# Eight-core hybrid decoder trunk: other places for the gates, masks and first units of the attention layer

## The chip, the cores and the metric

The kernel runs on 8 NeuronCores of one Trainium2 chip, each with one sequence of the batch. The metric is the device time of the slowest core in microseconds. Before the change it is 1769.53 us (median of 3 runs, 1767.97 to 1773.78).

## The reference

Two layers over a sequence of 2048 tokens with 1024 features. Layer 0 mixes tokens with a chunked gMLP, layer 1 with block-sparse attention (8 heads of 128; blocks of 256 keys); behind each comes a gated MLP with a causal convolution of width 3. The change lies in the attention:

```python
qkv = h @ w_qkv;  q, k = rope(q), rope(k)
k_mean = mean(k over each block of 256)
gate = q . k_mean;  gate = where(block is past, gate, -1e30)
sel = top_k(gate, 3)                        # 3 past blocks per query
out = softmax([scores of the selected blocks, masked causal scores of the own block]) @ v
h = h + out @ w_o
```

## The kernel before, in words

Five engines run written-out programs in order, tied by semaphores: TensorE (PE), VectorE (DVE), ScalarE (ACT), GpSimd (POOL), and SyncE (SP), which issues the DMAs of the mask rows. Weights come through four slots, issued by POOL.

**Units.** A head's queries, keys and values are made in 12 units, one per kind and token tile of 512 (`units`). A unit is 8 matmuls into a PSUM bank for q or k, 32 small ones for v. It is done in two chunks. A q or k unit is then rotated: ACT copies its halves crosswise into `r2` (lines 1127 and 1128), DVE multiplies the bank by the cosine into `r1` (1396), POOL multiplies `r2` by the sine (1579), and POOL (1586) or, for units 6 and later of head 0, DVE (1411) adds the two. `r1` and `r2` have two places each, so ACT's copy of a rotated unit waits for the sum of the rotated unit two before. Head 0's units run ahead of all attention, in the order `UNITS_FIRST`; those of head h+1 run in the steps of head h, in the order `UNITS` (`chunks_in`).

**Normalised input.** The attention layer's input is normalised by DVE in `dve_y` (1247), 8 instructions per token tile. The last token tile's 8 stand behind unit 0 of head 0. The units of that tile wait for the last of the 8.

**Steps.** A head has 20 steps, pairs (t, n) of query tile t and key block n with n < 2t+2, so steps 0 and 1 are of query tile 0, 2 to 5 of tile 1, 6 to 11 of tile 2 and 12 to 19 of tile 3. In step i PE does the scores of step i+2 (931), the chunks of the next head, the product of step i's probabilities with v (955), and then the extras. ACT does the exponential of step i+2 (1142). DVE does the normalising of a finished tile (1483, 1485), the masks of step i+1 (own block: 1459; selected blocks: 1470), the key sums (1400, 1404), the cosine products of units completed in this step, and the extras.

**Gate and flip.** These are extras. The gate multiplies q with the block means on PE (871). DVE adds the bias for past blocks (1433, `gm`), compares all pairs of blocks (1436, `cmpt`), counts (1439, `rank`), picks the first three (1441) and makes the row of limits `nm` (1444). The flip transposes `nm` on PE (881); DVE copies it into `mrow` (1450); SP writes it to DRAM and reads it back spread over all partitions, into `mrep2` with `mrep2d` for query tile 2 and into `mrep3` with `mrep3d` for tile 3. Query tile 2's masks wait for the former. For heads 1 to 7 the gate is in step 14 and the flip in step 18 of the head before. For head 0 the gate stands between the units and the first scores, and the flip in step 0.

**Banks.** Units, gates, flips and the turning of outputs (890) share PSUM banks by a fixed rotation (`bank_users`, `pe_take`): each waits for the reader of the bank's last user, a unit for the cosine product or the copy of v, a gate for `gm`, a flip for `mrow`. The first units also use the second score bank pair, so the scores of head 0's step 1 wait for units 10 and 11.

**Last head.** Head 7 has no next units; in their place PE does the output projection (903), whose sums DVE adds into `hT` (1492).

Of the kernel before, what the change touches and what calls it, by code (L numbers as in the profile page):

```python
# [133 lines left out]
NS = len(STEPS)  # L134

UNITS = [("k", 0), ("k", 1), ("k", 2), ("k", 3), ("q", 2), ("v", 0), ("q", 3), ("v", 1), ("q", 0), ("v", 2), ("q", 1), ("v", 3)]
UNITS_FIRST = [("k", 0), ("v", 0), ("k", 1), ("v", 1), ("k", 2), ("v", 2), ("q", 2), ("k", 3), ("q", 3), ("q", 0), ("q", 1), ("v", 3)]


def units(h):  # L140
    return UNITS_FIRST if h == 0 else UNITS


def place(h, kind, tt):
    return units(h).index((kind, tt))
# [29 lines left out]
def chunks_in(h, i):  # L175

    if h == 7:
        return []
    first = i + sum(STEPS[k][1] == 0 for k in range(i))
    return [first, first + 1] if STEPS[i][1] == 0 else [first]  # L180
# [8 lines left out]
def extras_in(h, i):  # L189

    x = []
    if i == 0 and h == 0:
        x.append(("flip", 0))
    if i == 1 and h not in (0, 4):
        x.append(("out", h - 1, 3))
    if i == (3 if h == 7 else 4):
        x.append(("out", h, 0))
    if i == (8 if h == 7 else 9):
        x.append(("out", h, 1))
    if i == (13 if h == 7 else 16):  # L200
        x.append(("out", h, 2))
    if h < 7 and i == 14:
        x.append(("gate", h + 1))
    if h < 7 and i == 18:
        x.append(("flip", h + 1))
    if h == 7 and i in (11, 17):
        x.append(("stat", (i - 11) // 6))
    if h == 7 and i in OUT_IN_LAST:
        tt, a, b = OUT_IN_LAST[i]
        x += [("wo", 1, tt, dc) for dc in range(a, b)]  # L210
    return x


def extras_behind(h):

    if h % 4 != 3:
        return []
    early = [("wo", 0, tt, dc) for tt in range(3) for dc in range(8)] if h == 3 else []
    late = [("wo", h // 4, 3, dc) for dc in range(8)]
    if h == 7:  # L220
        late.insert(2, ("stat", 2))
    return early + [("out", h, 3)] + late


def bank_users():

    order = [("unit", 0, u) for u in range(12)] + [("gate", 0)]
    for h in range(8):
        for i in range(NS):
            order += [("unit", h + 1, c // 2) for c in chunks_in(h, i) if c % 2 == 0]  # L230
            order += extras_in(h, i)
        order += extras_behind(h)
    bank, before, last = {}, {}, {}
    b = 1
    for user in order:
        if user[:2] == ("unit", 0):
            b = user[2] % 4
        else:
            b = user[2] % 2 if user[0] == "unit" else 1 - b % 2
        bank[user], before[user], last[b] = b, last.get(b), user  # L240
    return bank, before
# [17 lines left out]
def step_ahead(h, i, by):  # L259
    g = h * NS + i + by  # L260
    return (g // NS, g % NS) if g < 8 * NS else None
# [28 lines left out]
def build_nc():  # L290
# [127 lines left out]
    def sig(name, steps, by=1):  # L418
        return Signal(nc, name, steps, by)
# [84 lines left out]
    gate = sig("gate", [(h, w) for h in HEADS for w in ("gm", "cmp", "rank", "sel", "nm")])  # L504
# [71 lines left out]
    def bank_of(*user):  # L576
        return (a_bank + pb[2:4])[BANK[user]]
# [288 lines left out]
    def pe_gate(e, h):  # L866
        pe_take(e, "gate", h)
        e.wait_ge(km_ok.sem, km_ok.at[h])
        e.wait_ge(rope_ok.sem, rope_ok.at[h, place(h, "q", 3)])
        for a in range(8):  # L870
            mm = e.matmul(bank_of("gate", h)[:, a * 8:(a + 1) * 8], lhsT=qT[h % 2][:, (8 + a) * 128:(9 + a) * 128], rhs=kmb[:, :],
                          start=True, stop=True)
        mm.then_inc(gate_mm.sem, 1)
# [32 lines left out]
    def pe_extra(e, what, *at):  # L906
        if what == "stat":
            pe_take(e, "stat", *at)
            pe_stat_eight(e, at[0], bank_of("stat", at[0]))
        elif what == "gate":  # L910
            pe_gate(e, *at)
        elif what == "flip":
            pe_flip_mask(e, *at)
        elif what == "out":
            pe_turn_out(e, *at)
        else:
            pe_wo(e, *at)
# [41 lines left out]
    def pe_attn(e):  # L959
        for c in range(24):  # L960
            pe_chunk(e, 0, c)
            if c == 1:
                pe_stat(e, 1, 3, pb[4])
        pe_gate(e, 0)
        for i in range(AHEAD):
            pe_score(e, 0, i)
        for h in HEADS:
            for i in range(NS):
                ahead = step_ahead(h, i, AHEAD)
                if ahead:  # L970
                    pe_score(e, *ahead)
                for c in chunks_in(h, i):
                    pe_chunk(e, h + 1, c)
                if h < 7:
                    pe_pv(e, h, i)
                for extra in extras_in(h, i):
                    pe_extra(e, *extra)
                if h == 7:
                    pe_pv(e, h, i)
            for extra in extras_behind(h):  # L980
                pe_extra(e, *extra)
# [261 lines left out]
    def dve_y(e, g, p, a=0, b=8):  # L1243
        for c in range(a, min(b, by_vector(g, p))):
            if c == 0:
                e.wait_ge(rs_ok.sem, rs_ok.at[g, p])
            e.scalar_tensor_tensor(out=yT[:, c, cols(p)], in0=hT[:, c, cols(p)], scalar=gain(g, c), in1=rs_of(g, p),
                                   op0=ALU.mult, op1=ALU.mult).then_inc(y_ok.sem, 1)
# [165 lines left out]
    def dve_unit(e, h, u):  # L1414
        if h == 0 and u > 0 and u - 1 in rotated(h) and summed_by_vector(h, u - 1) and u not in rotated(h):
            dve_rope_sum(e, h, u - 1)
        if u in rotated(h):
            dve_rope(e, h, u)
            if h == 0 and u - 1 in rotated(h) and summed_by_vector(h, u - 1):
                dve_rope_sum(e, h, u - 1)  # L1420
        if h == 0:
            dve_key_sums_of(e, h, u)
# [6 lines left out]
    def dve_gates(e, h):  # L1429
        e.wait_ge(gate_mm.sem, gate_mm.at[h])  # L1430
        if h == 0:
            e.wait_ge(setup.sem, setup.at["negb"])
        e.tensor_tensor(out=gm[:, :, :], in0=bank_of("gate", h)[:, 0:64].rearrange("p (a b) -> p a b", a=8), in1=negb[:, :, :],
                        op=ALU.add).then_inc(gate.sem, 1)
        e.wait_ge(gate.sem, gate.at[h, "gm"])
        e.tensor_tensor(out=cmpt[:, :, :, :], in0=gm[:, :, :].unsqueeze(2).to_broadcast([128, 8, 8, 8]),
                        in1=gm[:, :, :].unsqueeze(3).to_broadcast([128, 8, 8, 8]), op=ALU.is_gt).then_inc(gate.sem, 1)
        e.wait_ge(gate.sem, gate.at[h, "cmp"])
        e.reduce_sum(out=rank[:, :, :], in_=cmpt[:, :, :, :], axis=AX.X).then_inc(gate.sem, 1)
        e.wait_ge(gate.sem, gate.at[h, "rank"])  # L1440
        e.scalar_tensor_tensor(out=rank[:, :, :], in0=rank[:, :, :], scalar=3.0, in1=elig[:, :, :], op0=ALU.is_lt,
                               op1=ALU.mult).then_inc(gate.sem, 1)
        e.wait_ge(gate.sem, gate.at[h, "sel"])
        e.tensor_scalar(out=nm[:, :, :], in0=rank[:, :, :], scalar1=BIG, scalar2=None, op0=ALU.mult).then_inc(gate.sem, 1)
# [60 lines left out]
    def dve_attn(e):  # L1505
        for u in range(12):
            dve_unit(e, 0, u)
            if u == 0:
                dve_y(e, 1, 3)
        dve_gates(e, 0)  # L1510
        dve_masks(e, 0, 0)
        for h in HEADS:
            for i in range(NS):
                done = bank_done_before(h, i)
                if done and not (h == 4 and i == 0):
                    dve_normalize(e, *done)
                after = step_ahead(h, i, 1)
                if after:
                    dve_masks(e, *after)
                for c in chunks_in(h, i - 1) if i > 0 else []:  # L1520
                    if c % 2 == 1:
                        dve_key_sums_of(e, h + 1, c // 2)
                for c in chunks_in(h, i):
                    if c % 2 == 1:
                        dve_unit(e, h + 1, c // 2)
                for extra in extras_in(h, i):
                    dve_extra(e, *extra)
            if h % 4 == 3:
                dve_normalize(e, h, 3, 1)
            for extra in extras_behind(h):  # L1530
                dve_extra(e, *extra)
        dve_y(e, 3, 2)
        dve_y(e, 3, 3)
# [227 lines left out]
```

## Time and profile before

| | |
|---|---|
| median of 3 runs | 1769.53 us |
| profiled execution | 1759.17 us, span 1757.4 us (core 7, the slowest) |
| spans of the cores | 1745.2 to 1757.4 us |
| PE, DVE, ACT, POOL busy | 95%, 74%, 57%, 14% of the span |
| attention layer | about 836 to 1286 us of the span |

Idle time of an engine counts only where the chain that ends last runs through it. A timeline line has the start, the length, engine and line, the operation with output and inputs, the count, and in brackets the engine's idle time before it with what ended it.

### The profile page before, as it was taken

The page shows a single profiled execution, that of the slowest core. Times are in us where ns is not written, and L with a number is a line of the kernel's source. Part 1 is how long each engine was busy: PE and PEld are TensorE (multiplying, and loading weights), DVE is VectorE, ACT ScalarE, POOL GpSimd, SP SyncE. Part 2 cuts the span into 40 slices and gives each one's busy share as a digit, 9 for nine tenths or more (in the row PEclk, how much of TensorE's full clock was granted, in tenths as well). Part 3 has the DMA queues.
Part 4 walks back from the last instruction along what each step waited for, and adds up shares of the span by engine and source line. Part 5 has one row for each costly group of instructions (what it writes and reads, how often), then busy time and mean ns, then how long its engine had stood idle before and what let it go on. Part 6 is the DMA issues. An engine that isn't in the chain of part 4 may idle for free.

```text
span 1757.4 us, 30464 instructions; the slowest of 8 cores (1745.2 to 1757.4 us)
## 1 busy us (share of the span) xinstructions
PE 1668.0 (95%) x9650; PEld 834.8 (48%) x9650; DVE 1303.0 (74%) x2156; ACT 1006.6 (57%) x1615; POOL 249.1 (14%) x276
## 2 busy tenths in 40 slices
PE   6999999999999999999798989998899999999997
PEld 2454445444444444444466653665444444444445
DVE  4485557659996599977666666666699992599967
ACT  4441243239981188853476762776569870388832
POOL 0000000000001100000454541553000000100000
PEclk9999999999999999999899999999999999999999
DMA  7864454443213542221121233322022213522114
GB/s 154 171 111 64 70 79 74 71 59 45 38 25 47 100 69 37 30 68 25 19 53 40 57 55 63 53 59 58 1 38 47 34 26 46 90 37 37 26 49 144
DMA packets 46523, 104.01 MB, mean 59 GB/s; under 512 B 3424, under 2 KB 21856, under 8 KB 45984
## 3 DMA queue, kind: packets, MB, share of 16 engines
q0 software_dynamic: 20736, 68.17, 26.0%
q1 hardware_dynamic: 25632, 33.90, 7.1%
q8 instruction: 82, 1.34, 0.3%
q14 instruction: 73, 0.60, 0.1%
HBM read 159.59 MB, written 10.62 MB: 97 GB/s over the span
## 4 chain that ended last, share of the span: by engine, by line
PE 82%; DVE 4%; DMA 4%; ACT 4%; issue 4%; POOL 0%; DVEq 0%; SPq 0%; ACTq 0%; POOLq 0%
PE pb L738 17%; PE pair L738 17%; PE pair L664 6%; PE pb L759 4%; PE pair L759 4%; PE pair L807 4%; PE pb L807 4%; PE pb L716 3%; PE pb L903 3%; PE pair L716 3%; DMA mrep2d<-maskrows 3%; PE pair L650 3%; PE pb L650 3%; PE pb L862 2%; PE pair L931 2%
## 5 line engine op out<-in xcount | busy, mean ns | idle before, releaser
L738 PE MATMUL pair<-yT,wslot 128*128 128x512 bf16 x1408 | 311.4, 379 | 0.0
L738 PE MATMUL pb<-yT,wslot 128*128 128x512 bf16 x1408 | 311.2, 379 | 0.1
L1333 DVE SCALAR_TENSOR_TENSOR tu<-au,cst,tu 128x512 f32<-128x512 f32 x352 | 262.5, 746 | 15.2 <-ACT tu L1097 4.9
L1333 DVE SCALAR_TENSOR_TENSOR tg<-ag,cst,tg 128x512 f32<-128x512 f32 x352 | 261.7, 743 | 6.1 <-ACT tg L1097 5.3
L1555 POOL DMA_DIRECT2D wslot<-wts x134 | 72.8, 544 | 1207.2 <-PE pb L738 541.9
L738 PEld LDWEIGHTS pb<-yT,wslot 128*128 128x128 bf16 x1408 | 137.7, 98 | 166.5 <-issue 0.6
L738 PEld LDWEIGHTS pair<-yT,wslot 128*128 128x128 bf16 x1408 | 137.7, 98 | 166.1 <-issue 0.2
L1142 ACT ACTIVATE pT<-pair 128x1024 bf16<-128x1024 f32 (+1 forms) x160 | 149.0, 937 | 68.8 <-PE pair L931 66.4
L862 PE MATMUL pb<-yT,wslot 128*128 128x512 bf16 x480 | 120.7, 383 | 0.7 <-DVE mrow L1450 0.7
L664 PE MATMUL pair<-yT,wslot 128*128 128x512 bf16 x512 | 120.0, 379 | 1.2 <-ACT uT L1062 1.2
L1377 DVE TENSOR_TENSOR actT<-tg,tu 128x512 bf16<-128x512 f32 x176 | 119.7, 682 | 0.0
L1119 ACT ACTIVATE tg<-tg 128x512 f32<-128x512 f32 x176 | 111.3, 632 | 6.6 <-DVE tg L1333 4.7
L1396 DVE TENSOR_TENSOR r<-pb,cosT 128x512 f32<-128x512 f32 x60 | 41.4, 690 | 93.0 <-ACT r L1128 92.9
L955 PE MATMUL pb<-vh,pT 128*128 128x129 bf16 x1088 | 92.6, 222 | 17.4 <-DVE pT L1470 11.6
L1579 POOL TENSOR_TENSOR r<-r,sinT 128x512 f32<-128x512 f32 x64 | 85.5, 1336 | 159.9 <-ACT r L1128 159.9
L1092 ACT ACTIVATE ag<-pair 128x512 f32<-128x512 f32 x88 | 52.6, 598 | 89.3 <-PE pair L738 89.1
L1015 ACT ACTIVATE sq_mid<-hT 128x512 bf16<-128x512 f32 (+1 forms) x72 | 41.8, 581 | 101.1 <-DVE hT L1357 100.2
L955 PEld LDWEIGHTS pb<-vh,pT 128*128 128x128 bf16 x1088 | 74.1, 99 | 48.9 <-issue 28.4
L931 PE MATMUL pair<-qT,kT 128*128 128x512 bf16 (+1 forms) x320 | 90.0, 364 | 2.9 <-DVE qT L1411 1.9
L903 PE MATMUL pb<-attnT,wslot 128*128 128x512 bf16 x256 | 66.0, 399 | 16.7 <-DVE hT L1492 7.2
L807 PE MATMUL pair<-actT,more 128*128 128x512 bf16 (+1 forms) x396 | 78.2, 355 | 0.0
L759 PE MATMUL pb<-actT,wslot 128*128 128x512 bf16 x352 | 77.3, 379 | 0.0
(169 smaller groups left out, 2572.7 us busy)
## 6 DMA issues: line engine op xcount, KB each, us to landing
wslot<-wts POOLq DMA_DIRECT2D x104, 512.0 KB, 6.4
wslot<-wts POOLq DMA_DIRECT2D x22, 352.0 KB, 4.9
mrep<-maskrows SPq DMA_DIRECT2D x8, 768.0 KB, 11.3
outT<-hT SPq DMA_DIRECT2D x6, 1024.0 KB, 4.2
hT<-xT SPq DMA_DIRECT2D x4, 1024.0 KB, 19.4
hT<-xT SPq DMA_DIRECT2D x2, 2048.0 KB, 25.1
mrep<-maskrows SPq DMA_DIRECT2D x8, 512.0 KB, 10.2
more<-wts POOLq DMA_DIRECT2D x10, 352.0 KB, 12.7
```

The costliest lines, as they stand in the source:

```text
L664: mm = e.matmul(pb[i % 4][:, :], lhsT=wu[:, k, fc % 2, :], rhs=yT[:, k, ts(half * 2 + tt)], start=k == 0, stop=k == 7)
L738: mm = e.matmul(pb[bank], lhsT=wu[:, k, b, :], rhs=yT[:, k, ts(tt)], start=k == 0, stop=k == 7)
L759: mm = e.matmul(pb[m % 8], lhsT=wd[:, k, :], rhs=actT[:, k, ts(tt)], start=k == 0, stop=k == 10)
L807: mm = e.matmul(pb[dc][:, 0:width(p)], lhsT=wd[:, k, :], rhs=actT[:, k, cols(p)], start=k == 0, stop=k == 10)
L862: mm = e.matmul(bank[:, :], lhsT=wqk[:, k, "qk".index(kind), :], rhs=yT[:, k, ts(tt)], start=k == 0, stop=k == 7)
L903: mm = e.matmul(bank_of("wo", hg, tt, dc)[:, :], lhsT=wo[:, k, :], rhs=attnT[:, k, ts(tt)], start=k == 0, stop=k == 3)
L931: mm = e.matmul(pair[g % 2][:, j, c0:512], lhsT=kT[s][:, kt * 128:(kt + 1) * 128], rhs=qT[s][:, t * 512 + c0:(t + 1) * 512], start=True, s ...
L955: mm = e.matmul(o_bank[x][:, qi * O_STEP:qi * O_STEP + 129], lhsT=p[:, j, ql * 128:(ql + 1) * 128], rhs=vh[s][:, kt, 0:129], start=kt == 0 ...
L1119: e.activation(out=tg[:, i, :], in_=tg[:, i, :], func=AF.Gelu_apprx_tanh).then_inc(gate_gelu.sem, 1)
L1142: e.activation(out=pT[g % 3][:, :, c0:512], in_=pair[g % 2][:, :, c0:512], func=AF.Exp, scale=scale).then_inc(p_exp.sem, 1)
L1333: e.scalar_tensor_tensor(out=t[:, i, :], in0=a[:, lo:lo + 512], scalar=cw(l, chunk, k), in1=t[:, i, :], op0=ALU.mult, op1=ALU.add).then_in ...
L1377: e.tensor_tensor(out=actT[:, n // 4, ts(n % 4)], in0=tg[:, i, :], in1=tu[:, i, :], op=ALU.mult).then_inc(act_ok.sem, 1)
```

## The change

Five edits in the schedule; no operation is added or dropped.

- `UNITS_FIRST`: the units of the last token tile (k3, q3, v3) come last; q0 and q1 move ahead of q2.
- The 8 instructions of `dve_y` for the last token tile are done in three parts, behind units 2, 4 and 6 of head 0 (3, 3 and 2).
- Head 0's gate becomes an extra of step 0, its flip one of step 1; the gate takes its place in the rotation of the banks accordingly.
- Head 7's gate goes from step 14 to step 13 of head 6, its flip from step 18 to step 15.
- DVE's work on a gate is cut in two: `gm` and `cmpt` stay in the gate's step, `rank`, the pick and `nm` go into a new function, `dve_choice`, in the step after, behind that step's masks and units.

```diff
-UNITS_FIRST = [("k", 0), ("v", 0), ("k", 1), ("v", 1), ("k", 2), ("v", 2), ("q", 2), ("k", 3), ("q", 3), ("q", 0), ("q", 1), ("v", 3)]
+UNITS_FIRST = [("k", 0), ("v", 0), ("k", 1), ("v", 1), ("k", 2), ("v", 2), ("q", 0), ("q", 1), ("q", 2), ("k", 3), ("q", 3), ("v", 3)]
...
-    if i == 0 and h == 0:
-        x.append(("flip", 0))
+    if i < 2 and h == 0:
+        x.append(("gate", 0) if i == 0 else ("flip", 0))
...
-    if h < 7 and i == 14:
+    if h < 7 and i == (13 if h == 6 else 14):
         x.append(("gate", h + 1))
-    if h < 7 and i == 18:
+    if h < 7 and i == (15 if h == 6 else 18):
         x.append(("flip", h + 1))
...
-    order = [("unit", 0, u) for u in range(12)] + [("gate", 0)]
+    order = [("unit", 0, u) for u in range(12)]
...
-        pe_gate(e, 0)
         for i in range(AHEAD):
             pe_score(e, 0, i)
...
                         in1=gm[:, :, :].unsqueeze(3).to_broadcast([128, 8, 8, 8]), op=ALU.is_gt).then_inc(gate.sem, 1)
+
+    def dve_choice(e, h):
         e.wait_ge(gate.sem, gate.at[h, "cmp"])
         e.reduce_sum(out=rank[:, :, :], in_=cmpt[:, :, :, :], axis=AX.X).then_inc(gate.sem, 1)
...
             dve_unit(e, 0, u)
-            if u == 0:
-                dve_y(e, 1, 3)
-        dve_gates(e, 0)
+            if u in (2, 4, 6):
+                dve_y(e, 1, 3, (u - 2) // 2 * 3, (u - 2) // 2 * 3 + 3)
         dve_masks(e, 0, 0)
...
                     if c % 2 == 1:
                         dve_unit(e, h + 1, c // 2)
+                for extra in extras_in(h, i - 1):
+                    if extra[0] == "gate":
+                        dve_choice(e, extra[1])
                 for extra in extras_in(h, i):
                     dve_extra(e, *extra)
```

## Rows read from the trace of the kernel before

**Rows 1.** The page's first part: busy time, share of the span, instructions.

```profile
PE 1668.0 (95%) x9650; PEld 834.8 (48%) x9650; DVE 1303.0 (74%) x2156; ACT 1006.6 (57%) x1615; POOL 249.1 (14%) x276
```

**Rows 2.** PE's waits from 830 to 1300 us: total, times, longest.

```profile
PE pb L955 <- DVE pT L1470: 11.6, 9, 2.1
```

**Rows 3.** Timeline of DVE, head 0, steps 14 to 16.

```profile
906.18 1.44 DVE L1436 TENSOR_TENSOR cmpt<-gm 128x512 bf16<-128x512 f32 x1
907.72 0.69 DVE L1439 TENSOR_REDUCE rank<-cmpt 128x64 f32<-128x512 bf16 x1
...
908.96 1.29 DVE L1470 TENSOR_TENSOR pT<-pT,mrep 128x1024 bf16<-128x1024 bf16 x2
```

**Rows 4.** Timeline of PE: steps 16 and 17 of head 0, step 16 of head 5.

```profile
909.80 0.62 PE L955 MATMUL pb<-vh,pT 128*128 128x129 bf16 x8 [1.15 <-DVE pT L1470]
...
911.55 0.62 PE L955 MATMUL pb<-vh,pT 128*128 128x129 bf16 x8
...
1163.25 0.62 PE L955 MATMUL pb<-vh,pT 128*128 128x129 bf16 x8 [1.15 <-DVE pT L1470]
```

**Rows 5.** Timeline of PE, head 6, steps 14 to 16.

```profile
1201.73 0.34 PE L871 MATMUL pb<-kmb,qT 128*128 128x8 bf16 x8 [0.53 <-DVE r L1396]
...
1206.44 0.62 PE L955 MATMUL pb<-vh,pT 128*128 128x129 bf16 x8 [1.27 <-DVE pT L1470]
```

**Rows 6.** Timeline of DVE, head 6 from step 13, and head 7's step 5.

```profile
1200.67 0.69 DVE L1396 TENSOR_TENSOR r<-pb,cosT 128x512 f32<-128x512 f32 x1 [1.88 <-ACT r L1128]
...
1211.62 0.68 DVE L1450 COPY mrow<-pb 8x1024 bf16<-8x1024 bf16 x1 [0.20 <-PE pb L881]
...
1227.15 0.69 DVE L1470 TENSOR_TENSOR pT<-pT,mrep 128x1024 bf16<-128x1024 bf16 x1 [5.17 <-DMA mrep2d<-maskrows]
```

**Rows 7.** Timeline of PE, head 7, step 6.

```profile
1228.59 3.57 PE L903 MATMUL pb<-attnT,wslot 128*128 128x512 bf16 x8 [4.92 <-DVE hT L1492]
```

**Rows 8.** Busy time by window: length, engines, granted clock, DMA share, GB/s.

```profile
1229.00:1235.00 6.00, 6.00 (x26) 2.90 (x25) 3.12 (x7) 1.73 (x4) 0.00 (x0) 0.57 0.01 3
```

**Rows 9.** Spans and clocks of cores 6 and 7.

```profile
core 6: 1755.3 us, clock 0.991
core 7: 1757.4 us, clock 0.990
```

**Rows 10.** Timeline of PE on core 6, head 7, step 6.

```profile
1224.21 3.41 PE L903 MATMUL pb<-attnT,wslot 128*128 128x512 bf16 x8 [3.62 <-DVE hT L1492]
```

**Rows 11.** Timeline of PE, head 0: units, gate, first scores, steps 0 to 2.

```profile
850.36 3.61 PE L862 MATMUL pair<-yT,wslot 128*128 128x512 bf16 x16 [3.18 <-DVE r L1396]
...
865.23 0.34 PE L871 MATMUL pb<-kmb,qT 128*128 128x8 bf16 x8 [4.30 <-DVE kmb L1404]
867.50 1.44 PE L931 MATMUL pair<-qT,kT 128*128 128x512 bf16 x4 [1.93 <-DVE qT L1411]
869.78 1.01 PE L931 MATMUL pair<-qT,kT 128*128 128x512 bf16 x2 [0.84 <-ACT pT L1142]
870.59 3.62 PE L862 MATMUL pb<-yT,wslot 128*128 128x512 bf16 x8
...
878.19 0.59 PE L931 MATMUL pair<-qT,kT 128*128 128x512 bf16 x2
```

**Rows 12.** Timeline of DVE, head 0: normalised input, mask row, first selected mask.

```profile
841.75 7.86 DVE L1247 SCALAR_TENSOR_TENSOR yT<-hT,cst,rs_mid 128x512 bf16<-128x512 f32 x8
...
876.35 0.67 DVE L1450 COPY mrow<-pb 8x1024 bf16<-8x1024 bf16 x1
...
886.64 0.68 DVE L1470 TENSOR_TENSOR pT<-pT,mrep 128x1024 bf16<-128x1024 bf16 x1
```

**Rows 13.** Timeline of ACT, head 0: crosswise copies of two units, one after another.

```profile
857.68 0.59 ACT L1127 ACTIVATE r<-pb 64x512 f32<-64x512 f32 x1 [2.06 <-DVE qT L1411]
...
860.94 0.59 ACT L1127 ACTIVATE r<-pb 64x512 f32<-64x512 f32 x1 [2.06 <-DVE kT L1411]
```

**Rows 14.** DMA issues from 870 to 905 us: count, KB, us to landing.

```profile
mrep2d<-maskrows SPq DMA_DIRECT2D x1, 64.0 KB, 7.3
```

## The prediction

> **What bounds the kernel now.** I read the engines' busy shares first: PE works 95% of the span, no other engine over 74% [rows 1]. So time can only come from the stretches in which PE stands, and the list of PE's waits over the attention layer comes next. Its line for the product with v behind DVE's masks holds 11.6 us in nine waits [rows 2]. The timelines of PE and DVE then say what stood in front of each wait. Three places matter.
>
> In each head with a gate in step 14, PE stands 1.15 us ahead of the product of step 16: 909.80 in head 0 is the first, 1163.25 in head 5 the last of six, all within 0.01 us of 1.15 [rows 4]; in head 6 it is 1.27 us [rows 5]. DVE at that time runs the gate's five instructions, and the mask that PE wants starts only at 908.96, behind the last of them [rows 3].
>
> In head 7, step 6, PE stands 4.92 us [rows 7], because DVE waits 5.17 us for the mask rows (`mrep2`, `mrep2d`) and the sums of the projection queue behind that wait [rows 6].
>
> In head 0 PE stands 3.18 us in the units, 4.30 us for the gate, then 1.93 and 0.84 us at the first scores [rows 11].
>
> The clock makes two of these dearer. After the 4.92 us wait, 8 matmuls take 3.57 us [rows 7], where 16 of the same shape took 3.61 us after the 3.18 us wait [rows 11]; the stretch from 1229 to 1235 us has a granted clock of 0.57, so most of it is at 1.2 GHz and the rest at 2.4 [rows 8]. Likewise the first unit of head 1 takes 3.62 us at 870.59 [rows 11].
>
> **The choice in two parts, heads 0 to 5.** `rank`, the pick and `nm` move behind the mask of step 16. They fill 907.72 to 908.96, so that mask starts at about 907.7, ends 0.7 later at 908.4 [rows 3]; PE is free for its product at 909.80 - 1.15 = 908.65 [rows 4]. The wait goes: 6 x 1.15 = 6.9 us. What is late next is the mask of step 17, now behind the choice: 908.4 + 1.24 + 0.65 = 910.3, against PE's reach of 911.55 - 1.15 = 910.4 [rows 3, 4]. That is just in time. `nm` is wanted only in step 18. Bounds: nothing gained (the wait moves whole to step 17) to 6.9 us. I take 6.9.
>
> **Head 7's gate and flip sooner.** This costs something in head 6. In step 13 `gm` stands behind the cosine product that ends at 1201.36 [rows 6], and by the rotation the next unit's chunk, in step 14, needs the bank that `gm` reads. So that chunk starts at about 1201.6; it and the product with v take some 1.35 us, to 1203.0. Before, PE waited 0.53 us for a bank, did the gate at 1201.73 and went on at about 1201.95 [rows 5]. That is 1.0 us later. In step 15 the flip waits for `nm`. DVE does `cmpt` (1.44), the mask of step 15 (0.65 to 1.2, POOL works beside it) and the choice (1.24 and 0.2) from 1201.6 on [rows 3], so `nm` is there at about 1205.4. PE reaches the flip at 1204.7, stands 0.7, takes 0.6, and stands 0.5 more in step 16, as that unit's bank waits for `mrow`. Sum 1.0 + 0.7 + 0.6 + 0.5 = 2.8; the 1.27 us wait of step 16 is gone [rows 5]; step 17 begins 1.4 us later than before (0.1 for handovers taken off). The flip no longer stands in step 18, but PE then waits there for the last rotated query, whose copies and sums follow the unit and not the flip, so I count nothing back. Cost 1.4 us; bounds 0.5 (the flip's time comes back) and 3.
>
> The gain is in head 7. `mrow` is copied at 1206.2 instead of 1211.62 [rows 6], and the masks are wanted 1.4 us later, at 1221.98 + 1.4 = 1223.4 (the wait before ended at 1227.15 and lasted 5.17). Before, the rows needed 1227.15 - 1211.62 = 15.5 us from the copy; the same from 1206.2 ends at 1221.7. In head 0 they needed at most 886.64 - 876.35 = 10.3 us [rows 12]. Both are in time, so the 4.92 us go. With them goes the slow clock: 6.0 us busy at 0.57 are 3.4 us of work, so 2.6 us lost [rows 8]. Together 7.5 us on core 7. But the metric is the slowest core, and core 6, with a span of 1755.3 against 1757.4 us [rows 9], stood only 3.62 us, and its 8 matmuls took 3.41 us instead of 1.8 [rows 10]: it gets at least 5.2 us and comes out at 1750.1, core 7 at 1749.9. So this is worth 1757.4 - 1750.1 = 7.3 us. Bounds: 0 (another wait holds PE there) and 7.5.
>
> **Head 0.** After the eight instructions of `dve_y` (7.86 us at 841.75, 0.98 each [rows 12]) PE waits for the product of the second key tile. Cut in three, they let that product through, so the 3.18 us go; but the summing of the rotated units bounds PE here all the same, since each copy waits for a sum and two copies lie 860.94 - 857.68 = 3.26 us apart [rows 13]. I follow DVE: from 841.75 it idles some 1.5 us for the second key tile, then does two products and two key sums (0.7 each) and six `dve_y` (0.7 to 0.98), to about 851.3; q0's product, a key sum, two more `dve_y`, q1's product and q0's sum bring it to 855.4; the sums of q1 and q2 follow at 3.26: 858.7 and 861.9. The last q tile's copies (1.25) and product (0.7, with handovers 0.25) end at 864.1. PE has done its units by 859.5 and the scores of step 0, but those of step 1 use the bank of that last q unit: they start at 864.2, and the third ones, behind the first exponential (0.84 as in row 869.78), at 865.0 instead of 869.78 [rows 11]. That is 4.8 us gained.
>
> Steps 0 and 1 took 878.19 - 869.78 = 8.41 us [rows 11], 3.62 of it the unit at 1.2 GHz. Now PE stands some 4.7 us ahead of them, nearer to the 4.92 and 4.30 us waits after which the clock fell than to the 3.18 us after which it did not, so I keep 1.2 GHz. Third scores and unit 4.3, copies, product and `gm` 2.3, `cmpt` 1.2 [rows 3], the normalising of tile 0 0.6, the choice 1.3, the flip 0.6: 10.3 us, 1.9 more than before. At 2.4 GHz it is 8.2.
>
> The mask row now starts just behind the start of step 2; before, at 876.35, it started 1.84 us ahead of it. The rows landed just in time: issue about 879.1 plus 7.3 [rows 14], wanted at 886.64 [rows 12]. So they come about 1.8 us late in step 5, and some 0.8 of that is slack of PE: cost 1.0 us, bounds 0 and 1.8. Head 0 in sum: -4.8 + 1.9 + 1.0 = -1.9 us. Ends: -5.1 at full clock, +1 in the second rival.
>
> The Trainium skill, DMA: Bandwidth & Descriptors (Latency and other measured facts), puts the fixed cost of a DMA at about 2 us; here the small read-back took 7.3 us [rows 14], behind the larger one on the same queue. By the page's figure as an estimate the rows would be in time and head 0 would give 2.9 us; the measurement decides.
>
> **Sum.** -6.9 + 1.4 - 7.3 - 1.9 = -14.7 us. The profiled execution took 1759.17 us with a span of 1757.4: it comes to 1744.5. It lies 0.6% under the median of the runs, 1769.53; the same 14.7 us taken from that give 1754.8.
>
> **The rivals.**
> *The wait moves on.* The mask of step 17 has only 0.1 us in hand, and `cmpt` at 1.44 us [rows 3] is about twice the 0.69 of the reduction over as many elements, so DVE can be slower than I count. If the wait only changes its step, 6.9 us stay: 1761.7. For it: the small margin. Against: POOL has no work in that part of the steps.
> *Three short waits keep the clock down in head 0.* PE would stand for the last `dve_y`, for the last q unit's bank and for the flip. If the units k3, q3 and v3 too run at 1.2 GHz (3.6 instead of 1.8 us each, mostly in the shadow of DVE), the third scores come 1.5 us later and steps 1 and 2 another 1.4: head 0 then gives +1, in all 1757.7. Against: the 3.18 us wait left the clock up [rows 11]. The Trainium skill, TensorE: Matmul & The Clock Gate (HAM oscillation), has such waits paid once for each burst between them.
> *The last head's rows are late anyway.* If they share the DMA engines with the weights as before and still take 15.5 us from a copy that is itself late, some 3 us of wait and its clock stay: about 1759.
> *Slower: the choice holds the masks.* In step 15 of heads 0 to 5 the choice stands in order ahead of all later masks. If it stood behind a product that waits for ACT, as the one at 1200.67 (1.88 us idle and 0.69 [rows 6]), the masks of step 17 would be 2.6 us later still, PE would stand there, and if these waits brought the clock down too, each would cost another 2.6 us [rows 8]: 6 x (2.6 + 2.6) = 31 us on top of the forecast, 1754.8 + 31 = 1786. It turns the sign from 14.7 / 6 = 2.5 us per head on. Against: by the table of chunks no rotated unit ends in step 15.
>
> **How the numbers follow.** Forecast 0.55; wait moves on 0.15; clock in head 0 0.12; last head late 0.1; slower 0.06; 0.02 that the edits have no effect at all. A run of this kernel is told from no change by 0.3%, 5.3 us. The first four cases are all more than that ahead of 1769.53, but two of them together are near it, so: faster 0.82, within 0.3% 0.12, slower 0.06. Forecast's own range is 1750 to 1759 (full clock in head 0 and the flip's time back: -4; terms late by a few tenths per head: +4). For 8 in 10 I reach to the rivals: 1748 to 1764.
>
> **What would show it.** Right: no wait of 1.15 us ahead of the product of step 16 in heads 0 to 5, and none over 0.3 in step 17; `mrow` of head 7 some 4 to 6 us sooner against the steps and DVE's 5.17 us wait gone; the granted clock 1.0 in step 6 of head 7; in head 0 one wait of 4 to 5 us at the scores of step 1, then waits of 1 to 2 us at the flip, and a new wait of DVE of 1 to 2 us for `mrep2d`. Wrong: the same idle time of PE under other lines, or a span that falls by under 5 us.

## The result and the profile after

The changed kernel takes 0.9913 of the time before, with a 95% interval of 0.9889 to 0.9936: it is faster by 0.64 to 1.11%. The median of its five runs is 1757.12 us against 1769.53; two of the five were disturbed (one die at a lower clock), the ratio leaves them out, and the median of the other three is 1753.56 us. The forecast was 1754.8 us with a range of 1748 to 1764.

The page of the changed kernel begins with the span, then each engine's busy time, share and instructions:

```profile
span 1749.8 us, 30464 instructions; the slowest of 8 cores (1741.3 to 1749.8 us)
PE 1673.6 (96%) x9650; PEld 835.3 (48%) x9650; DVE 1305.1 (75%) x2156; ACT 1007.1 (58%) x1615; POOL 249.5 (14%) x276
```

No engine does less [rows 1]; PE's share rose because the span fell under the same work. PE's waits on core 7 from 830 to 1300 us (total, times, longest) show what went and what came:

```profile
PE pb L862 <- DVE yT L1246: 5.4, 1, 5.4
...
PE pair L931 <- DVE r L1395: 2.5, 1, 2.5
PE pb L881 <- DVE nm L1445: 2.3, 2, 1.6
...
PE pb L857 <- DVE gm L1432: 1.6, 1, 1.6
PE pb L862 <- DVE gm L1432: 1.5, 1, 1.5
```

The line of 11.6 us in nine waits [rows 2] has no successor on this core. The largest new line is one wait of 5.4 us for the normalised input, which was not forecast there.

**Where the time went, by stage.** The attention layer can be cut at rows of PE's timeline: the first unit, and each turning of a finished tile (line 890 of both kernels). "Start" is first unit to first turning, "head 0" to "head 6" run from the first turning of a head to the first of the next, four turnings on, and "step 6 of head 7" is the stretch between the first and second turning of head 7. The table gives the difference from the kernel before in one profiled execution of each, as the median over the eight cores, in us; the last columns are kernels of the experiments below.

| stage | forecast | changed | changed, again | choice alone | last head alone | start alone |
|---|---|---|---|---|---|---|
| start | -2.9 | -1.2 | -1.8 | 0.0 | 0.0 | -1.3 |
| head 0 | +1.0 - 1.15 | -1.3 | -1.1 | -1.3 | 0.0 | 0.0 |
| heads 1 to 5, each | -1.15 | -1.3 to -2.3 | -0.9 to -1.5 | -1.3 to -1.6 | -0.2 to +0.3 | -0.3 to 0.0 |
| head 6 | +1.4 | +1.3 | +1.3 | -1.4 | +1.2 | 0.0 |
| step 6 of head 7 | -5.2 to -7.5 | -5.0 | -5.0 | -2.7 | -5.0 | -1.6 |
| whole layer | -14.7 | -14.5 | -14.3 | -14.4 | -4.9 | -1.8 |

The layer as a whole gives the forecast's 14.7 us within a few tenths, in the median: the cores range from 7.2 to 19.1. That the total came so near is in part luck: the medians of heads 0 to 5 add to 9.0 us where 6.9 - 1.0 = 5.9 were forecast, while the start gives 1.2 where 2.9 were, and step 6 of head 7 gives 5.0 where the sum has 7.3. Medians of one execution each do not add up, and two entries stand under parts that do not touch them: in step 6 of head 7, -2.7 and -1.6 us come from mask rows that landed at other times in those executions, and they make the layer of the choice alone look as good as that of the whole change. The span of this profiled execution fell by only 7.6 us, 1757.4 to 1749.8, because of stages that the change does not touch: on the eight cores the first unit came 1.5 to 5.3 us later than before (-1.9 to +1.4 in the second profile of the same kernel), and what follows the attention took 2.7 to 3.6 us longer on all of them (on core 7 the granted clock from 1480 to 1580 us is 0.97, before it was 1.00). Core 7 was the slowest before and core 3 is now, so the difference of two spans also compares two cores. In the second profile of the changed kernel the slowest core's span is 1743.1 us, 14.3 under 1757.4.

### The profile page after: what moved, and what is told of

Read it like the earlier page. It is cut to its first block, busy times and chain, and to the rows that moved or that the text cites. A ratio compares the mean times of both kernels' runs of the same rounds, so it can differ in the third digit from the quotient of the medians.

```text
span 1749.8 us, 30464 instructions; the slowest of 8 cores (1741.3 to 1749.8 us)
## 1 busy us (share of the span) xinstructions
PE 1673.6 (96%) x9650; PEld 835.3 (48%) x9650; DVE 1305.1 (75%) x2156; ACT 1007.1 (58%) x1615; POOL 249.5 (14%) x276
## 4 chain that ended last, share of the span: by engine, by line
PE 85%; ACT 4%; DVE 4%; issue 3%; DMA 2%; POOL 0%; DVEq 0%; ACTq 0%; SPq 0%; POOLq 0%
PE pb L738 18%; PE pair L738 18%; PE pair L664 6%; PE pair L759 4%; PE pb L759 4%; PE pair L807 4%; PE pb L807 4%; PE pb L903 3%; PE pb L716 3%; PE pb L862 3%; PE pair L716 3%; PE pb L650 3%; PE pair L650 3%; PE pair L931 2%; PE pb L955 2%
## 5 line engine op out<-in xcount | busy, mean ns | idle before, releaser
L738 PE MATMUL pb<-yT,wslot 128*128 128x512 bf16 x1408 | 314.8, 382 | 0.1
L738 PEld LDWEIGHTS pb<-yT,wslot 128*128 128x128 bf16 x1408 | 138.5, 98 | 169.4 <-issue 12.7
L862 PE MATMUL pb<-yT,wslot 128*128 128x512 bf16 x480 | 122.0, 386 | 7.0 <-DVE yT L1246 5.4
L759 PE MATMUL pair<-actT,wslot 128*128 128x512 bf16 x352 | 77.3, 379 | 0.0
```

The lines of the kernel that those rows point to most:

```text
L738: mm = e.matmul(pb[bank], lhsT=wu[:, k, b, :], rhs=yT[:, k, ts(tt)], start=k == 0, stop=k == 7)
L759: mm = e.matmul(pb[m % 8], lhsT=wd[:, k, :], rhs=actT[:, k, ts(tt)], start=k == 0, stop=k == 10)
L862: mm = e.matmul(bank[:, :], lhsT=wqk[:, k, "qk".index(kind), :], rhs=yT[:, k, ts(tt)], start=k == 0, stop=k == 7)
```

## The experiments

Theory: the choice takes 1.15 us off each head, the early flip some 5 us off head 7 at 1.4 in head 6, and the start nearly balances. Rival for the start: the order of the units is good for more, but something makes `dve_y` slow.

**The three parts by themselves.** The first kernel has only the choice in two parts; the second only head 7's gate and flip in steps 13 and 15 of head 6; the third only head 0's part (order of the units, `dve_y` in three, gate and flip in steps 0 and 1, with head 0's choice in step 1). The cuts show their main lines.

```diff
e1 (on the kernel before):
+    def dve_choice(e, h):
         e.wait_ge(gate.sem, gate.at[h, "cmp"])
...
+                for extra in extras_in(h, i - 1):
+                    if extra[0] == "gate":
+                        dve_choice(e, extra[1])
e2 (on the kernel before):
-    if h < 7 and i == 14:
+    if h < 7 and i == (13 if h == 6 else 14):
...
-    if h < 7 and i == 18:
+    if h < 7 and i == (15 if h == 6 else 18):
e3 (on the kernel before):
-    if i == 0 and h == 0:
-        x.append(("flip", 0))
+    if i < 2 and h == 0:
+        x.append(("gate", 0) if i == 0 else ("flip", 0))
...
-            if u == 0:
-                dve_y(e, 1, 3)
+            if u in (2, 4, 6):
+                dve_y(e, 1, 3, (u - 2) // 2 * 3, (u - 2) // 2 * 3 + 3)
```

> The kernel before with the choice in two parts and nothing else (head 0's choice right behind its gate). Theory A (the choice is worth its own 6 to 7 waits): the 1.15 us wait of PE ahead of the product of step 16 is gone in heads 0 to 5 and the 1.27 us one in head 6, no new wait over 0.3 us in step 17; about 8 us less, 1762. Head 7's wait of 2 to 5 us for the mask rows stays. Rival B (the wait moves on to step 17): waits of 0.8 to 1.2 us ahead of the product of step 17 instead, within 2 us of the kernel before.

Measured, as a ratio to the kernel before on the same chip with its 95% interval: 0.9946 [0.9926, 0.9965]. Heads 0 to 5 each lose 1.3 to 1.6 us, and head 6, whose gate is still in step 14 here, 1.4. The wait of 1.15 us is gone in all of them on every core, and none over 0.15 us stands at step 17; what the remaining 0.15 to 0.45 us are was not traced. DVE's wait for the mask rows in head 7 stays, 1.6 to 4.5 us by core.

> The kernel before with head 7's gate in step 13 and flip in step 15 of head 6 and nothing else. Theory A: head 6 becomes 1 to 2 us longer (a wait of about 1.6 us for gm in step 14, one of 0.5 for mrow in step 16), head 7's DVE wait for mrep2d is gone on all cores, and with it 2 to 8 us by core; slowest core about 5 us less, 1764. Rival B (the rows are late anyway, the DMAs set it): DVE still waits over 1.5 us for mrep2d in head 7, and the time is the same or 1 to 2 us more.

Measured: 0.9967 [0.9951, 0.9983]. PE on core 7, head 6 (start, length, operation, and in brackets the idle time before it), pays for the gate, the masks, the bank and then the last rotated query:

```profile
1198.49 1.05 PE L857 MATMUL pb<-wslot,yT 128*128 128x128 bf16 x16 [1.59 <-DVE gm L1433]
...
1201.92 0.62 PE L955 MATMUL pb<-vh,pT 128*128 128x129 bf16 x8 [0.59 <-DVE pT L1470]
...
1204.08 1.02 PE L862 MATMUL pb<-yT,wslot 128*128 128x512 bf16 x4 [0.46 <-DVE mrow L1450]
...
1211.29 0.59 PE L931 MATMUL pair<-qT,kT 128*128 128x512 bf16 x2 [0.90 <-POOL qT L1586]
```

Without the choice in two parts one more wait, 0.59 us for a mask, stands in step 15, and none of 0.7 us at the flip. In head 7 the wait for the mask rows is gone on all cores; step 6 falls by 7.75 us on core 7.

> The kernel before with the new order of head 0's units, the normalised input in three parts, and head 0's gate and flip in steps 0 and 1; the later gates and head 7 as before. Theory A (the three parts of dve_y run beside POOL at 1.5 us each, so nearly all is lost again): PE waits about 5.4 us for the last dve_y and 2 to 2.5 us for the last q unit's bank; up to the turning of tile 0 of head 0 it is 0 to 2 us shorter, and the time is within 3 us of the kernel before. Rival B (the start carries a large part of the gain): 4 us or more less than before up to there.

Measured: 0.9988 [0.9975, 1.0001], a gain that this measurement does not tell from none. The large new wait is already there, so it belongs to this part (PE, core 7):

```profile
857.54 3.57 PE L862 MATMUL pb<-yT,wslot 128*128 128x512 bf16 x8 [5.39 <-DVE yT L1246]
```

The three gains, 0.54, 0.33 and 0.12%, add to 0.99% where the whole change has 0.87%: within the intervals, they add. Of 1760 us they are about 9.5, 5.8 and 2.1 us; the forecast's terms were 6.9, 7.3 - 1.4 = 5.9 and 1.9.

**What makes `dve_y` slow at the start.** In the changed kernel DVE's rows of line 1246 on core 7 show two durations for one operation, three at 4.42 and 4.84 us and two at 1.40:

```profile
848.99 4.42 DVE L1246 SCALAR_TENSOR_TENSOR yT<-hT,cst,rs_mid 128x512 bf16<-128x512 f32 x3
...
854.53 4.84 DVE L1246 SCALAR_TENSOR_TENSOR yT<-hT,cst,rs_mid 128x512 bf16<-128x512 f32 x3
...
860.49 1.40 DVE L1246 SCALAR_TENSOR_TENSOR yT<-hT,cst,rs_mid 128x512 bf16<-128x512 f32 x2
```

That is 1.47 and 1.61 us each in the mean, then 0.70. The single instructions of the first two rows took 1.07, 1.76 and 1.75, and 1.50, 1.75 and 1.74 us; the last two 0.73 and 0.74. POOL's timeline on the same core tells them apart:

```profile
849.65 1.54 POOL L1589 TENSOR_TENSOR kT<-r,r 128x512 bf16<-128x512 f32 x1
851.38 1.48 POOL L1582 TENSOR_TENSOR r<-r,sinT 128x512 f32<-128x512 f32 x1 [0.19 <-ACT r L1127]
854.22 1.26 POOL L1589 TENSOR_TENSOR kT<-r,r 128x512 bf16<-128x512 f32 x1 [1.35 <-DVE r L1395]
855.44 3.38 POOL L1582 TENSOR_TENSOR r<-r,sinT 128x512 f32<-128x512 f32 x2
864.53 1.27 POOL L1582 TENSOR_TENSOR r<-r,sinT 128x512 f32<-128x512 f32 x1 [5.71 <-ACT r L1127]
```

The slow groups have POOL's products and sums beside them, the pair at 860.49 has none: POOL is idle from 858.8 to 864.5. The next kernel tests it: POOL's sine product of head 0 works on 16 of the 512 columns.

```diff
+                w = 16 if h == 0 else 512
-                e.tensor_tensor(out=r2[:, k % 2, :], in0=r2[:, k % 2, :], in1=sinT[:, ts(tt)], op=ALU.mult)
+                e.tensor_tensor(out=r2[:, k % 2, 0:w], in0=r2[:, k % 2, 0:w], in1=sinT[:, tt * 512:tt * 512 + w], op=ALU.mult)
```

> The changed kernel, POOL's sine product of head 0 cut to 16 of 512 columns (so head 0's queries and keys are not fully rotated); its sums stay. Theory A (dve_y is slow because POOL works beside it): the first two groups of three dve_y take about 2.2 to 3.5 us instead of 4.4 and 4.8, and PE's wait for the last dve_y falls from 5.4 to under 3 us. Rival B (the groups are slow for another reason, such as the copies of ACT or the place behind the key sums): they keep 1.4 to 1.6 us each, and PE's wait stays at 5 us or more.

Measured: 1741.05 us in one run, 1760.17 for the kernel before on that chip. DVE's groups on core 7 fall to 0.95 us each in the mean:

```profile
845.47 2.84 DVE L1246 SCALAR_TENSOR_TENSOR yT<-hT,cst,rs_mid 128x512 bf16<-128x512 f32 x3
...
849.42 2.83 DVE L1246 SCALAR_TENSOR_TENSOR yT<-hT,cst,rs_mid 128x512 bf16<-128x512 f32 x3
```

and PE's wait to a third, with the clock up behind it (8 matmuls in 1.89 us):

```profile
855.11 1.89 PE L862 MATMUL pb<-yT,wslot 128*128 128x512 bf16 x8 [1.76 <-DVE yT L1246]
...
864.27 1.57 PE L931 MATMUL pair<-qT,kT 128*128 128x256 bf16 x4 [3.33 <-DVE r L1395]
```

The start stage then gives 5.0 us instead of 1.2; how much of that is the shorter product itself, which every rotated unit passes through, this kernel does not separate. That `dve_y` is slow because of POOL's work beside it is shown. What is left of the excess is again no matter of the mean: in each group the first instruction took 1.51 and 1.50 us, the other two 0.74 each, and the first stands beside POOL's sum, which stays whole here.

The Trainium skill, SBUF — State Buffer (Who interferes with whom), says that a VectorE instruction with two SBUF inputs contends with a GpSimd instruction that reads SBUF, under an exclusive lock, and that the order of issue decides which of them waits. The trace agrees in kind: in this kernel the `dve_y` begun at 849.42, inside POOL's sum (849.11 to 850.37), ended 0.55 us behind that sum, and in the changed kernel `dve_y` and POOL's products take turns from 855.44 on. It does not agree with a full exclusion: one of each there takes 1.68 us, where 0.74 and 1.27 one after the other would be 2.0.

**Where `dve_y` stands.** One kernel puts all eight back behind unit 0, with the rest of the change kept; one spreads them 2, 2, 1 and 3 behind units 0, 2, 4 and 7.

```diff
e5:
-            if u in (2, 4, 6):
-                dve_y(e, 1, 3, (u - 2) // 2 * 3, (u - 2) // 2 * 3 + 3)
+            if u == 0:
+                dve_y(e, 1, 3)
e6:
-            if u in (2, 4, 6):
-                dve_y(e, 1, 3, (u - 2) // 2 * 3, (u - 2) // 2 * 3 + 3)
+            if u in (0, 2, 4, 7):
+                dve_y(e, 1, 3, *{0: (0, 2), 2: (2, 4), 4: (4, 5), 7: (5, 8)}[u])
```

> The changed kernel, with all 8 dve_y behind unit 0 again, the new order of the units kept. Theory A (what bounds the start is the run of DVE's products and sums; dve_y beside POOL at 1.5 us only shifts it): the wait of PE for the last dve_y (5.4 us) is gone, one of about 3.2 us for the second key tile's product is back; up to the turning of tile 0 about 1 us shorter than with the change. Rival B (the three parts are right in principle, and the new order needs them): 2 us or more longer than with the change.

Measured: 1750.06 us in one run (1761.32 before on that chip); the start gives 0.9 us, neither 1 us more than with the change nor 2 us less. PE on core 7 pays in the old place and again at the scores of step 1:

```profile
851.72 4.91 PE L862 MATMUL pair<-yT,wslot 128*128 128x512 bf16 x16 [3.19 <-DVE r L1395]
...
868.89 1.57 PE L931 MATMUL pair<-qT,kT 128*128 128x256 bf16 x4 [4.86 <-DVE r L1395]
```

The three parts of `dve_y` thus bring only 0.3 to 0.9 us themselves in these profiles; they exchange a wait of 3.19 us and one of 4.86 for one of 5.38 and one of 2.52.

> The changed kernel, with dve_y behind units 0, 2, 4 and 7 (2, 2, 1 and 3): five fill DVE's idle time or stand beside POOL, three stand behind the sum of the first q unit, where POOL does little. Theory A (the term that was wrong was dve_y beside POOL): PE's wait for the last dve_y falls from 5.4 to under 2 us, the scores of step 1 start 3 to 5 us sooner after the first unit, and the time is 2 to 5 us under the changed kernel. Rival B (the chain of copies and sums sets the start whatever dve_y does): the scores of step 1 move by under 1 us.

Measured: 0.9905 [0.9881, 0.993]; the start gives 3.3 us. PE's wait was to fall under 2 us and did not:

```profile
857.12 3.57 PE L862 MATMUL pb<-yT,wslot 128*128 128x512 bf16 x8 [4.37 <-DVE yT L1246]
...
866.43 0.38 PE L931 MATMUL pair<-qT,kT 128*128 128x256 bf16 x2 [0.60 <-DVE r L1395]
867.16 0.59 PE L931 MATMUL pair<-qT,kT 128*128 128x512 bf16 x2 [0.34 <-ACT pT L1141]
```

The last three `dve_y` stand behind unit 7's product and q0's sum, which follow ACT's copies, and end only just ahead of 857.12. But the scores of step 1 come 30.1 us behind the first unit instead of 31.6, and they now wait 0.60 us.

**The gate ahead of the products.** In DVE's step `gm` and `cmpt` are done ahead of the cosine products, so that PE's wait for `gm` in head 6 goes.

```diff
+                for extra in extras_in(h, i):
+                    if extra[0] == "gate":
+                        dve_gates(e, extra[1])
...
-                    dve_extra(e, *extra)
+                    if extra[0] != "gate":
+                        dve_extra(e, *extra)
```

> The changed kernel, with gm and cmpt of a gate ahead of the cosine products of the same step on DVE. Theory A (in head 6 gm waits only because it stands behind the product that waits for ACT): the 1.6 us wait of PE for gm in step 14 of head 6 is gone, head 6 loses at least 1 of its 1.6 us; in head 0 the 1.5 us wait for gm is mostly gone too and nm comes about 1 us sooner; 2 to 3 us under the changed kernel. Rival B (DVE's work is only moved: the product, the r1 copy and the bank come later instead): head 6 stays 1.3 to 1.6 us longer than before the change, with a wait for the product in its place.

Measured: 0.9906 [0.9885, 0.9927]. Head 6 costs nothing (-0.1 us instead of +1.3), as PE has no wait for `gm` there. The start gives 0.6 us, half or less of what the change gives there (1.2 and 1.8): DVE's order on core 7 in head 0 shows it:

```profile
870.93 0.22 DVE L1432 TENSOR_TENSOR gm<-pb,negb 128x64 f32<-128x64 f32 x1 [2.32 <-PE pb L871]
871.25 0.69 DVE L1435 TENSOR_TENSOR cmpt<-gm 128x512 bf16<-128x512 f32 x1
871.86 0.68 DVE L1395 TENSOR_TENSOR r<-pb,cosT 128x512 f32<-128x512 f32 x1
```

The product of head 1's first unit waits behind the gate, and the flip stands 2.58 us instead of 1.60. `cmpt` takes 0.69 us here, where POOL's next product begins only at 871.68; behind the product, with a sum of POOL beside it, it took 1.44 [rows 3].

**Both, and a third spread.** Then e6 with e7, and a spread of 2, 2, 2, 2 behind units 0, 2, 4, 6 with the gate first in head 6 alone.

```diff
e9 (in place of the changed kernel's lines):
+            if u in (0, 2, 4, 6):
+                dve_y(e, 1, 3, u, u + 2)
...
+                if h == 6:
+                    for extra in extras_in(h, i):
+                        if extra[0] == "gate":
+                            dve_gates(e, extra[1])
...
-                    dve_extra(e, *extra)
+                    if extra[0] != "gate" or h != 6:
+                        dve_extra(e, *extra)
```

> The changed kernel with dve_y in 2, 2, 1 and 3 behind units 0, 2, 4, 7 and with gm and cmpt ahead of the products. Theory A: the two gains add, 4 to 7 us under the changed kernel, about 1% to 1.3% under the kernel before. Rival B (one eats the other, as both only let PE reach the flip of head 0 sooner): no more than the better of the two.

Measured: 0.9899 [0.9882, 0.9915], the lowest value of all. In its profile head 6 is 0.2 us shorter than before the change, and the start gives 2.2 us, less than e6's 3.3, so the two gains do not add in full there.

> The changed kernel with dve_y in pairs behind units 0, 2, 4 and 6, and with gm and cmpt ahead of the product in head 6 only. Theory A (dve_y must be done by the time PE has its nine units, and the sums go on meanwhile): the wait of PE for the last dve_y is under 2 us, the third scores come 1 to 2 us sooner than with 2, 2, 1 and 3; from the first unit to the turning of tile 0 of head 0 some 4 to 5 us less than before the change, head 6 at most 0.4 us longer than before it; 5 us or more under the changed kernel. Rival B (the chain of sums sets the start and PE's wait is in its shadow): from the first unit to tile 0's turning no shorter than the 3.3 us less of the spread 2, 2, 1, 3.

Measured: 0.9907 [0.9891, 0.9924]. Head 6 is 0.2 us shorter than before the change; the start gives 2.5, less than e6's 3.3 although the third scores come sooner behind the first unit, 30.0 us against 30.9. PE on core 7:

```profile
857.22 3.52 PE L862 MATMUL pb<-yT,wslot 128*128 128x512 bf16 x8 [3.23 <-DVE yT L1246]
...
867.01 0.38 PE L931 MATMUL pair<-qT,kT 128*128 128x256 bf16 x2 [2.33 <-DVE r L1395]
867.58 1.01 PE L931 MATMUL pair<-qT,kT 128*128 128x512 bf16 x2 [0.19 <-ACT pT L1141]
868.39 3.08 PE L862 MATMUL pb<-yT,wslot 128*128 128x512 bf16 x8
```

The wait for `dve_y` fell to 3.23 us, not under 2. The second wait, 2.33 us, stood where e6 had 0.60, and the third scores behind it took 1.01 us instead of 0.59 and head 1's first unit 3.08 instead of 1.89: the clock was down in that part, the window of 868 to 872 us has a granted clock of 0.65. So the gate came 4.1 us behind the third scores, in e6 2.6.

**The change again**, on the chip of e9, for the comparison:

> The changed kernel itself, beside the one above on the same chip. Theory A (its three parts add): 0.8% to 1.1% under the kernel before, 14 to 19 us; a wait of PE of 5.4 us for the last dve_y again. Rival B (part of its 0.87% was the run): under 0.6%.

Measured: 0.9912 [0.9896, 0.9929], nearly the ratio of the first measurement, and its second profile has the 5.4 us wait again:

```profile
857.41 3.57 PE L862 MATMUL pb<-yT,wslot 128*128 128x512 bf16 x8 [5.40 <-DVE yT L1246]
```

The variants e6 to e9 lie at 0.9899 to 0.9907. All their intervals overlap that of the change, so none is shown to be better, though the stages say where each saves: e6 1.5 to 2 us in the start, e7 1.4 in head 6.

## Why the prediction was right, and where a step failed

**The choice.** The place and what is late next came as forecast, and the size nearly so: 1.3 us each in the median of heads 0, 2, 4 and 5, against 1.15. DVE on core 7, steps 14 to 16 of head 0, now has the mask for step 16 ahead of the choice:

```profile
910.12 1.44 DVE L1435 TENSOR_TENSOR cmpt<-gm 128x512 bf16<-128x512 f32 x1
911.48 0.68 DVE L1471 TENSOR_TENSOR pT<-pT,mrep 128x1024 bf16<-128x1024 bf16 x1
912.08 0.67 DVE L1440 TENSOR_REDUCE rank<-cmpt 128x64 f32<-128x512 bf16 x1
...
913.20 0.20 DVE L1445 TENSOR_SCALAR nm<-rank 128x64 bf16<-128x64 f32 x1
913.31 0.69 DVE L1471 TENSOR_TENSOR pT<-pT,mrep 128x1024 bf16<-128x1024 bf16 x1
```

against [rows 3], where the whole gate stood ahead of it. PE's products of steps 16 and 17 have no bracket, so no wait [rows 4]:

```profile
912.42 0.62 PE L955 MATMUL pb<-vh,pT 128*128 128x129 bf16 x8
...
914.18 0.62 PE L955 MATMUL pb<-vh,pT 128*128 128x129 bf16 x8
```

The mask of step 17 ends at 914.0, 0.2 us ahead: "just in time", as forecast, and the rival in which the wait moves on failed by that little. POOL's sum there ends at 911.0 (1.53 us from 909.48), so it touches `cmpt` alone, whose 1.44 us contained it already; the choice and the mask behind it run undisturbed, which was the argument against that rival.

**Head 6.** The wait for `gm`, the 0.7 us for `nm` and the 0.5 for `mrow` are there, on core 7 in PE's timeline:

```profile
1193.05 1.05 PE L857 MATMUL pb<-wslot,yT 128*128 128x128 bf16 x16 [1.59 <-DVE gm L1432]
...
1197.06 0.61 PE L881 MATMUL pb<-ident,nm 128*8 128x128 bf16 x8 [0.72 <-DVE nm L1445]
...
1198.66 1.02 PE L862 MATMUL pb<-yT,wslot 128*128 128x512 bf16 x4 [0.46 <-DVE mrow L1451]
...
1205.95 0.59 PE L931 MATMUL pair<-qT,kT 128*128 128x512 bf16 x2 [0.97 <-POOL qT L1589]
```

The last is the place where the forecast counted nothing back for the flip; 0.4 us came back behind step 16, as head 6 was 1.7 us longer up to the turning in step 16 and 1.3 at its end. Cost 1.3 us against 1.4.

**Head 7.** `mrow` is copied 16.7 us ahead of the first mask of tile 2, which has no wait (DVE, core 7):

```profile
1197.84 0.68 DVE L1451 COPY mrow<-pb 8x1024 bf16<-8x1024 bf16 x1 [0.33 <-PE pb L881]
...
1214.57 0.68 DVE L1471 TENSOR_TENSOR pT<-pT,mrep 128x1024 bf16<-128x1024 bf16 x1
```

Before it waited 5.17 us [rows 6]. Step 6 gives 7.8 us on core 7 (forecast 7.5), 5.2 on core 6 (forecast at least 5.2), and 1.2 to 7.4 on the others. The granted clock from 1218 to 1224 us is 1.00, where before 0.57 stood in that step [rows 8]. The forecast's 7.3 us was counted on the slowest core: the spans before, each less what its core gained in this step, have their largest at 1750.1 us on core 6, as forecast, though the median of the gains is only 5.0.

**Head 0: the sum near, a term mis-sized.** Forecast -1.9 us, measured -1.2 and -1.8 in the start, and nothing for the masks on most cores. The step that failed is the price of `dve_y`, "0.7 to 0.98" each. The 0.98 was the mean of a row of eight [rows 12], and that row mixes two regimes. POOL in the kernel before, core 7:

```profile
841.12 1.27 POOL L1579 TENSOR_TENSOR r<-r,sinT 128x512 f32<-128x512 f32 x1 [15.85 <-ACT r L1128]
842.53 1.54 POOL L1586 TENSOR_TENSOR kT<-r,r 128x512 bf16<-128x512 f32 x1
844.02 1.72 POOL L1579 TENSOR_TENSOR r<-r,sinT 128x512 f32<-128x512 f32 x1
850.41 1.27 POOL L1586 TENSOR_TENSOR kT<-r,r 128x512 bf16<-128x512 f32 x1 [4.67 <-DVE r L1396]
```

Three of the eight stood beside POOL and took 1.19, 1.76 and 1.75 us; then POOL stood still until DVE's next product, and the other five took 0.74 each. Cut in three and put between POOL's products, six of the eight took 4.42 + 4.84 = 9.3 us, where 4.2 to 5.9 were counted. So q0's product began 18.9 us after the first unit instead of about 15.4. From there to the scores of step 1 it was 12.7 us, where the forecast has 12.9 (851.3 to 864.2): the chain of sums was right, and the miss stands ahead of it. The "one wait of 4 to 5 us at the scores of step 1" came somewhere else: PE stood 5.38 us for the last `dve_y`, then 2.52 at the scores, 1.47 at the gate's bank, 1.60 at the flip. PE, core 7:

```profile
862.23 3.33 PE L862 MATMUL pb<-yT,wslot 128*128 128x512 bf16 x8 [5.38 <-DVE yT L1246]
...
872.03 1.57 PE L931 MATMUL pair<-qT,kT 128*128 128x256 bf16 x4 [2.52 <-DVE r L1395]
873.40 2.90 PE L862 MATMUL pb<-yT,wslot 128*128 128x512 bf16 x8
878.79 1.02 PE L862 MATMUL pb<-yT,wslot 128*128 128x512 bf16 x4 [1.47 <-DVE gm L1432]
881.59 0.61 PE L881 MATMUL pb<-ident,nm 128*8 128x128 bf16 x8 [1.60 <-DVE nm L1445]
```

Up to the third scores this gave some 1.7 us (33.9 behind the first unit at 835.91 before, about 32.2 now), not 4.8. The other two terms missed the other way, which is why the sum stayed near. Steps 0 and 1 lost 1.1 us on core 7 instead of 1.9: the clock fell at k3 (8 matmuls in 3.33 us, as the second rival had it) and was up again for q3, in the shadow of DVE; behind the 2.52 us wait head 1's first unit took 2.90 us and not 3.6, with a granted clock of 0.66 from 872 to 877 us. The mask rows, forecast 1.8 us late at a cost of 1.0, differ by core. In the two profiles of the changed kernel DVE's waits for them in head 0 are 1.50 us at most, and core 7 has none over 0.3 in the first and 0.59 in the second. PE stood for them 1.42 us on core 1 in the first profile and on cores 4, 5 and 6 in the second, where head 0 then gave nothing or lost up to 1.7 us; on the other twelve it was 0.2 us at most, and head 0 gave 0.8 to 1.6 us.

**Not in the forecast.** Two of the nine waits of [rows 2], 1.42 and 2.09 us, stood in heads 1 and 3 for mask rows on core 7, and they are not in the changed kernel's profile of that core: these heads gave 4.6 and 3.7 us there, and its layer 17.9 where the forecast's terms make 6.9 - 1.4 + 7.5 + 1.9 = 14.9. On core 1 two such waits stand, 2.8 us together, the one in head 0 and one in head 3. These rows land at other times in other executions; what sets that was not tried. Nor was it tried why the stages around the attention took longer in the first profile of the changed kernel.

## What to carry to other kernels

Do not take the mean of a grouped row as the price of an instruction that you move: ask which of the group had another engine beside it, and price the new place by the rows with the same neighbour. In an engine that works in order, what nobody needs yet (the choice) belongs behind what someone waits for (the mask), and a read-back through memory is started as soon as its source exists, even at a microsecond's cost elsewhere. Compare stages over all cores rather than two spans, as the slowest core and the stages around the change differ from one execution to the next.

## What the runs showed of the hardware

- DVE's `SCALAR_TENSOR_TENSOR` on 128 x 512 with two inputs in SBUF takes 0.73 to 0.74 us alone and 1.07 to 1.76 beside POOL's products and sums; `cmpt` 0.69 alone and 1.44 beside a sum. POOL's own product goes from 1.27 to 1.69 (3.38 for two). DVE's cosine product, which has one input in PSUM, kept 0.69 us beside POOL's product (845.63 beside 845.61 in the changed kernel).
- A wait of 5.4 us was followed by 8 matmuls in 3.3 to 3.6 us, one of 1.76 us by 8 in 1.89. Two waits of 4.37 and 0.60 us left head 1's first unit at 1.89 us; 3.23 and 2.33 us put it at 3.08.
